# Four products at once at the start of a stage, and an embedding product over seven PSUM banks, in a four-layer transformer kernel on one core

## The chip, the core and the metric

One core of a Trainium2 chip runs the whole kernel. The metric is the device time of one execution in microseconds (us). It was read three times for the kernel before: 2039.0, 2040.15 and 2040.8 us, median 2040.15.

Five engines work side by side, each through its own queue in order: TensorE (PE; its weight loads are listed as PEld), VectorE (DVE), ScalarE (ACT), GpSimd (POOL) and SyncE (SP). They wait for each other by semaphores only. PE's results land in PSUM, eight banks of 128 x 512 float32.

## The reference, cut to what matters

Two transformer blocks of two layers each, on 256 tokens of width 1024; the second block puts 16 meta tokens in front (272 tokens). All weights are float32.

```python
def first_block(x, p, ...):
    for i in range(2):
        z = rmsnorm(x, norm_mix[i]) @ w_in[i]
        ...
        x = x + mix @ w_out[i]
        x = x + square(relu(rmsnorm(x, norm_mlp[i]) @ w_ff1[i])) @ w_ff2[i]
        gate = sigmoid(rmsnorm(x, norm_ple[i]) @ w_ple_gate[i])
        x = x + gate * (p[i] @ w_ple[i])
```

The second block has the same frame: a normalised input product with attention behind it, a product with `w_out`, and a multilayer perceptron (MLP) of 4096 columns. It has no embedding (`w_ple`) at its end.

## The kernel before, in words

**Layout.** The residual x lies transposed in SBUF: 8 chunks of 128 rows (features) by 256 or 272 tokens. A product of weights and activations fills one PSUM bank with 128 output features: 8 chunks times 3 passes, so 24 matmuls. The three passes are those of a split precision: every float32 operand is a high part (rounded to fp32r) and a low part (the rest), and a product is high x high, then low weights x high, then high weights x low activations. `three_passes` (line 940 has the matmul) gives the order: all chunks of pass 1, all of pass 2, all of pass 3. With `tail=2` it first does this for chunks 0 to 5 and then for chunks 6 and 7.

**Weights.** They come as 274 units of 128 x 2048, streamed by SP into three raw buffers. A unit holds two products of 24 matmuls (columns 0 to 127 and 128 to 255). It is split in two halves: ACT makes the high part (`hi`, line 1448), DVE (line 1850) and POOL (line 2283) share the low part. Three split slots exist. A unit is split two units ahead of its use, and its slot is free once the last product of the unit three before is done.

**Activations.** As soon as a chunk of x is final (`x_done`, DVE line 1924 for the residual additions, 1967 for the gated embedding), ACT squares it (line 1463) and makes the gain-scaled high part (1464), POOL or, for chunk 7, DVE (line 1861) adds the squares up, and DVE makes the low part (1868). The sum over all rows is a matmul with ones (`norm_sum`, line 1001); ACT turns it into 1/rms with a logarithm and an exponential (1426, 1428). Products run on the unnormalised chunks, and 1/rms is multiplied in when a bank is emptied (evacuated).

**Order.** `Plan` writes one list of slots by hand, and every engine's program walks through the same list, taking what is its own. `product` puts a product, then through `leave` its evacuation, the deferred steps of the product before, and the two half splits of the unit two ahead, one behind each product of a unit. So what DVE, ACT and POOL do is laid out one product behind PE. Three banks (`GB`, 0 to 2) rotate for the products; banks 3 to 7 (`SB_`, `TB_`, `YB_`) belong to the attention steps and to `norm_sum`.

**The stages that the change touches.** Each layer begins with input products ("kv" and "q01" of the first block, "cq" and "ckv" of the second, with a small `lambda_` matmul, line 1167, between those two). After attention the merged result is made into `mix` chunks (high parts by ACT, low parts by DVE for odd chunks and by POOL, line 2367, for even ones), and `w_out` gives 8 products that are added to x. The MLP's first matrix (`ff1`) gives 32 products over 16 units. Each of these is evacuated in a chain: DVE multiplies and clips (1920), ACT squares into the high part (1515), POOL squares again (2306), DVE subtracts (1958); the chain works through two buffers `tmp`. `ff2` follows with 8 products. In the first block the embedding gives 8 short products of 6 matmuls ("ple", copied out by DVE, 1927), and 8 gate products, whose chain is DVE (1933), ACT sigmoid (1521), DVE (1965, 1967), then the next layer's chunk. In front of an MLP of the first block stands `p_split`, which splits the embedding's input (ACT 1643, POOL 2372).

The first product of a stage has `tail=2` (in `w_out`, `ff1` and the gates the first product of every unit has it); `norm_sum` stands behind the stage's first product.

Of the kernel before, what the change touches and what calls it, by code (L numbers as in the profile page):

```python
# [19 lines left out]
ACT = mybir.ActivationFunctionType  # L20
# [6 lines left out]
KC = D // 128  # L27
# [397 lines left out]
class Plan:  # L425
# [16 lines left out]
    def take(self, slot):  # L442
        self.put(*slot)
        if slot[0] == "gate_end":
            _, layer, k = slot
            self.chunk(("in", layer + 1), k)

# [13 lines left out]

    def bank(self, p):
# [18 lines left out]

    def product(self, p, halves=(), deferred=(), ends=False):
        self.bank(p)
        self.put("product", p)
        if ends:
            self.unit_end[p.unit] = p.key
        if self.pending:
# [26 lines left out]
    def project_tokens(self, key, unit, act, evac, args, **how):  # L514

        for n, arg in enumerate(args):
            p = Product((*key, n), unit, act, evac, c=n, arg=arg, form="tokens", by="s", **how)
            self.product(p, (n,) if n < 2 else (), ends=n == len(args) - 1)
            self.fill()

    def mlp(self, layer, first, stage_after):

        for n in range(16):
            self.project(("ff1", layer, n), first + n, ("h", layer, ("mlp", layer)), "relu_squared", (2 * n, 2 * n + 1),
                         fresh=True, deferred="f_lo", stage=("mlp", layer))
# [21 lines left out]
    def first_layer(self, layer):  # L547
# [9 lines left out]
        for n in range(4):  # L557
            self.w1_to_come.append(("w1_load", layer, n // 2, n % 2))
        self.project(("kv", layer), u0, act, "rows", [0, 1], stage=stage, fresh=True)
        self.load_w1()  # L560
        normed("q01", u0 + 1, "zq", 0)
        self.put("z_sum", layer, 0)
        self.load_w1()
        normed("q23", u0 + 2, "zq", 2)
        self.put("z_sum", layer, 1)
        self.load_w1()
        normed("k", u0 + 3, "zk", 0)
        self.retention_ready = False
# [34 lines left out]
        for k in range(KC):  # L603
            self.put("mix", layer, k)
        for n in range(4):
            self.project(("w_out", layer, n), u0 + 26 + n, ("mix", layer, None), "residual", (2 * n, 2 * n + 1), fresh=True,
                         stage=("mlp", layer))
# [7 lines left out]
        for n in range(4):  # L615
            self.flush()
            for c in range(2):
                k = 2 * n + c
                p = Product(("ple_gate", layer, k), u + 1 + n, ("h2", layer, ("ple", layer)), "gated", c=c, arg=k,
                            stage=("ple", layer), tail=2 if c == 0 else 0)  # L620
                halves = {0: (0, 1)} if n == 3 else {0: (0,), 1: (1,)}
                self.product(p, halves.get(c, ()), [("gate_end", layer, k)], ends=c == 1)
        self.flush()
# [47 lines left out]
    def second_layer(self, layer):  # L671
# [78 lines left out]
        for k in range(KC):  # L750
            self.put("mix", layer, k)
        for n in range(4):
            self.project(("w_out", layer, n), u + n, ("mix", layer, None), "residual", (2 * n, 2 * n + 1), fresh=True,
                         stage=("mlp", layer))
        self.pending = ("mlp", layer)
# [136 lines left out]
def tensor_program(nc, m, s, plan):  # L892
# [38 lines left out]

    def three_passes(p, u, out, sides, start, stop, event):

        n = p.kcs
        passes = [(part, k) for ks in (range(n - p.tail), range(n - p.tail, n)) for part in range(3) for k in ks]
        for at, (part, k) in enumerate(passes):
# [4 lines left out]
                       skip_group_check=True)  # L941
        i.then_inc(*s.product(event))
# [4 lines left out]
    def product(p):  # L947
        layer, nt = p.act[1], p.nt
# [13 lines left out]

        if p.before:
            for signal, event in release(s, p.before):
                yield from pe.wait_ge(signal, event)
        out = {"weights": ps[:p.width, p.bank, :nt], "tokens": ps[:, p.bank, :256], "values": ps[:, p.bank, :]}[p.form]
        yield from three_passes(p, u, out, sides, True, True, p.key)

# [398 lines left out]
    def diff_norm(layer, h):  # L1367
# [5 lines left out]

    do = {"product": product, "ff2": ff2, "compress": compress, "norm_sum": norm_sum, "nsa_norm": nsa_norm, "nsa_gate": nsa_gate,
          "nsa_hidden": nsa_hidden, "nsa_second": nsa_second, "nsa_kc": nsa_kc, "nsa_scores": nsa_scores, "nsa_turn": nsa_turn,
# [42 lines left out]
def scalar_program(nc, m, s, plan):  # L1418
# [65 lines left out]
    def evac(p):  # L1484
# [27 lines left out]
        elif p.evac == "relu_squared":  # L1512
            layer, k = p.act[1], p.arg
            yield from act.wait_ge(s.evac_v, p.key)
            i = activation(m.act("f", layer)[0][:, k, :p.nt], m.tmp[:, k % 2, :p.nt], ACT.Square)  # L1515
            i.then_inc(*s.f_hi((layer, k)))
        elif p.evac == "gated":
# [323 lines left out]
def vector_program(nc, m, s, plan):  # L1841
# [49 lines left out]
    def evac(p):  # L1891
# [29 lines left out]
        elif p.evac == "residual":  # L1921
            x = m.x[:, p.arg, TOK2 - nt:]
            yield from vec.wait_ge(s.product, finished(p))
            tt(x, x, out, ALU.add).then_inc(*s.x_done((p.stage, p.arg)))  # L1924
        elif p.evac == "ple":
            yield from vec.wait_ge(s.product, p.key)
# [33 lines left out]

    def gate_end(layer, k):
        g, x = m.tmp[:, k % 2, :SEQ], m.x[:, k, META:]
        yield from vec.wait_ge(s.sigmoid, ("ple", layer, k))
        yield from vec.wait_ge(s.evac_v, ("ple", layer, k))
        tt(g, g, m.ple[:, k, :], ALU.mult).then_inc(*vec.stepped())
# [592 lines left out]
```

## Time and profile before

| what | value |
|---|---|
| three runs | 2039.0, 2040.15, 2040.8 us; median 2040.15 |
| the profiled execution | 2046.05 us, of which the profile's span is 2044.7 |
| PE busy | 1929.5 us, 94% of the span |
| DVE, ACT, POOL busy | 1232.2, 980.8, 1017.3 us |
| mean granted clock of TensorE | 0.980 of full speed |

The profile is of one execution. Each row of a timeline gives the start, the time taken by the instructions merged into it, the engine, the line, what it writes and reads, how many there are (x), and in brackets the idle time of the engine just before and what ended it. Engines overlap, so busy times do not add up to the span. A matmul's end is modelled; the distance between the starts of two rows is the safer measure of pace.

### The profile page before, as it was taken

The page shows a single profiled execution, that of the slowest core. Times are in us where ns is not written, and L with a number is a line of the kernel's source. Part 1 is how long each engine was busy: PE and PEld are TensorE (multiplying, and loading weights), DVE is VectorE, ACT ScalarE, POOL GpSimd, SP SyncE. Part 2 cuts the span into 40 slices and gives each one's busy share as a digit, 9 for nine tenths or more (in the row PEclk, how much of TensorE's full clock was granted, in tenths as well). Part 3 has the DMA queues.
Part 4 walks back from the last instruction along what each step waited for, and adds up shares of the span by engine and source line. Part 5 has one row for each costly group of instructions (what it writes and reads, how often), then busy time and mean ns, then how long its engine had stood idle before and what let it go on. Part 6 is the DMA issues. An engine that isn't in the chain of part 4 may idle for free.

```text
span 2044.7 us, 37031 instructions
## 1 busy us (share of the span) xinstructions
PE 1929.5 (94%) x15282; PEld 1811.1 (89%) x15282; DVE 1232.2 (60%) x1794; ACT 980.8 (48%) x1696; POOL 1017.3 (50%) x872
## 2 busy tenths in 40 slices
PE   5999999998999999998999999899999999899999
PEld 5879899998879899997989878899999888789999
DVE  5466677657465677656465546677545654467753
ACT  3554544435454544435554556444335555554442
POOL 4344766655343766654432323666545233356663
PEclk9999999999999999999999999999999999899999
DMA  7423444544513454553422322345444223234453
GB/s 294 166 83 141 148 171 170 194 181 174 216 64 139 151 184 181 189 186 117 152 104 83 124 83 104 143 167 186 165 162 148 104 85 122 83 124 165 177 194 124
DMA packets 46087, 304.09 MB, mean 149 GB/s; under 512 B 6368, under 2 KB 9184, under 8 KB 9696
## 3 DMA queue, kind: packets, MB, share of 16 engines
q1 hardware_dynamic: 41792, 290.59, 39.3%
q10 hardware_dynamic: 4128, 11.14, 1.5%
q8 instruction: 122, 2.00, 0.4%
q14 instruction: 45, 0.37, 0.1%
HBM read 300.10 MB, written 1.05 MB: 147 GB/s over the span
## 4 chain that ended last, share of the span: by engine, by line
PE 63%; DVE 13%; issue 9%; ACT 8%; POOL 6%; ACTq 1%; DVEq 0%; POOLq 0%
PE ps L940 52%; DVE units_lo L1850 3%; ACT units_hi L1448 3%; POOL tmp L2306 2%; PE ps L1326 2%; POOL units_lo L2283 2%; ACT e L1589 1%; PE ps L1295 1%; DVE h_lo L1868 1%; DVE tmp L1920 1%; PE ps L1242 1%; POOL merge L2310 1%; ACT ff_hi L1515 1%; DVE small L2044 1%; PE ps L1267 1%
## 5 line engine op out<-in xcount | busy, mean ns | idle before, releaser
L2283 POOL TENSOR_TENSOR units_lo<-raw_units,units_hi 128x448 fp32r<-128x448 f32 (+2 forms) x548 | 741.2, 1369 | 480.1 <-ACT units_hi L1448 479.8
L1448 ACT ACTIVATE units_hi<-raw_units 128x1024 fp32r<-128x1024 f32 (+2 forms) x548 | 557.8, 1039 | 181.3 <-PE ps L940 147.4
L1850 DVE TENSOR_TENSOR units_lo<-raw_units,units_hi 128x576 fp32r<-128x576 f32 (+2 forms) x548 | 598.8, 1104 | 71.4 <-ACT units_hi L1448 70.8
L940 PE MATMUL ps<-h_hi,units_hi 128*128 128x256 f32 (+1 forms) x2512 | 390.6, 293 | 27.5 <-ACT units_hi L1448 20.1
L940 PE MATMUL ps<-h_hi,units_lo 128*128 128x256 f32 (+1 forms) x2512 | 375.7, 287 | 14.6 <-DVE units_lo L1850 7.7
L940 PE MATMUL ps<-h_lo,units_hi 128*128 128x256 f32 (+1 forms) x2512 | 369.3, 284 | 10.1 <-DVE h_lo L1868 9.0
L940 PEld LDWEIGHTS ps<-h_hi,units_hi 128*128 128x128 f32 x2512 | 335.7, 191 | 45.8 <-ACT units_hi L1448 20.1
L940 PEld LDWEIGHTS ps<-h_hi,units_lo 128*128 128x128 f32 x2512 | 332.9, 191 | 24.5 <-DVE units_lo L1850 15.6
L940 PEld LDWEIGHTS ps<-h_lo,units_hi 128*128 128x128 f32 x2512 | 329.7, 189 | 13.0 <-DVE h_lo L1868 11.0
L2306 POOL TENSOR_TENSOR tmp<-tmp 128x256 f32<-128x256 f32 (+1 forms) x128 | 101.8, 796 | 145.8 <-ACT ff_hi L1515 145.8
L1958 DVE TENSOR_TENSOR ff_lo<-tmp,ff_hi 128x256 fp32r<-128x256 f32 (+1 forms) x128 | 114.7, 896 | 80.8 <-POOL tmp L2306 80.7
L1515 ACT ACTIVATE ff_hi<-tmp 128x256 fp32r<-128x256 f32 (+1 forms) x128 | 53.0, 414 | 216.7 <-DVE tmp L1920 216.7
L940 PE MATMUL ps<-ff_hi,units_lo 128*128 128x256 f32 (+1 forms) x1024 | 143.1, 282 | 0.9 <-DVE units_lo L1850 0.9
L940 PE MATMUL ps<-ff_hi,units_hi 128*128 128x256 f32 (+1 forms) x1024 | 142.3, 281 | 0.0
L940 PE MATMUL ps<-ff_lo,units_hi 128*128 128x256 f32 (+1 forms) x1024 | 142.2, 281 | 0.0
L1924 DVE TENSOR_TENSOR x_res<-x_res,ps 128x256 f32<-128x256 f32 (+1 forms) x64 | 27.1, 423 | 177.3 <-PE ps L940 177.3
L940 PEld LDWEIGHTS ps<-ff_hi,units_lo 128*128 128x128 f32 x1024 | 130.3, 188 | 2.1 <-DVE units_lo L1850 1.9
L2294 POOL TENSOR_TENSOR sums<-sums,sq 128x256 f32<-128x256 f32 (+1 forms) x57 | 53.6, 940 | 156.5 <-ACT sq L1463 155.0
L940 PEld LDWEIGHTS ps<-ff_lo,units_hi 128*128 128x128 f32 x1024 | 130.3, 188 | 0.0
L940 PEld LDWEIGHTS ps<-ff_hi,units_hi 128*128 128x128 f32 x1024 | 130.3, 188 | 0.0
L1463 ACT ACTIVATE sq<-x_res 128x256 f32<-128x256 f32 (+1 forms) x70 | 29.2, 417 | 112.1 <-DVE x_res L1924 106.3
L1426 ACT ACTIVATE rn<-ps,consts 128x256 f32<-128x256 f32 (+6 forms) x44 | 25.5, 579 | 75.6 <-PE ps L1159 14.9
(377 smaller groups left out, 2443.9 us busy)
## 6 DMA issues: line engine op xcount, KB each, us to landing
raw_units<-in_stream SPq DMA_DIRECT2D x274, 1024.0 KB, 4.8
w_k<-in_w ACTq DMA_DIRECT2D x4, 1024.0 KB, 6.7
w_v<-in_w ACTq DMA_DIRECT2D x4, 1024.0 KB, 14.1
consts<-in_consts SPq DMA_DIRECT2D x1, 1136.0 KB, 14.0
x_res<-in_x SPq DMA_DIRECT2D x1, 1024.0 KB, 6.0
out_x<-x_res SPq DMA_DIRECT2D x8, 128.0 KB, 5.2
consts<-in_consts ACTq DMA_DIRECT2D x1, 928.0 KB, 6.2
merge<-merge ACTq DMA_DIRECT2D x8, 68.2 KB, 2.1
```

Of the source, the lines that this page charges most:

```text
L940: i = matmul(out, stationary, moving, start=start and at == 0, stop=stop and at == len(passes) - 1, skip_group_check=True)
L1326: return matmul(out, stationary, moving, start=False, stop=True, skip_group_check=True)
L1426: activation(dst, sums, ACT.Ln, bias=bias, scale=factor / dim).then_inc(*act.stepped())
L1448: i = activation(m.hi[:, slot, cols], m.raw[:, u % NRAW, cols], ACT.Copy)
L1463: activation(squares, x, ACT.Square).then_inc(*s.squared((stage, k)))
L1515: i = activation(m.act("f", layer)[0][:, k, :p.nt], m.tmp[:, k % 2, :p.nt], ACT.Square)
L1850: i = tt(m.lo[:, slot, begin:cut], m.raw[:, u % NRAW, begin:cut], m.hi[:, slot, begin:cut].bitcast(F32), ALU.subtract)
L1924: tt(x, x, out, ALU.add).then_inc(*s.x_done((p.stage, p.arg)))
L1958: i = tt(low[:, k, :nt], m.tmp[:, k % 2, :nt], high[:, k, :nt].bitcast(F32), ALU.subtract)
L2283: i = tt(m.lo[:, slot, cut:end], m.raw[:, u % NRAW, cut:end], m.hi[:, slot, cut:end].bitcast(F32), ALU.subtract)
L2294: tt(cols, cols, m.sq[:, k % 2, :nt], ALU.add).then_inc(*s.sums_p((stage, k)))
L2306: tt(r, r, r, ALU.mult).then_inc(*s.squared_p((layer, p.arg)))
```

## The change

A new slot `opening` takes four products (two units) and works through them together: chunks 0 to 5 of all four, then `norm_sum`, then chunk 6 of all four, then chunk 7 of all four. It uses the banks 4, 6, 7 and 3 of the attention steps for them. The next unit's two halves are split during the opening, those of the unit after it behind its first two evacuations. All four evacuations stand behind the opening. Openings replace the first two units of the input products, of `w_out`, of `ff1` and of the gates: 14 in the program. In the second block `lambda` moves behind the four products. The 8 embedding products take banks 3, 4, 6, 7, 0, 1, 2 and 3 again, in turn copied out by DVE and by ACT.

```diff
-    def product(self, p, halves=(), deferred=(), ends=False):
-        self.bank(p)
+    def product(self, p, halves=(), deferred=(), ends=False, of_mixers=None):
+        self.bank(p, of_mixers)
         self.put("product", p)
...
+    def opening(self, first, second, deferred=None):
+        self.flush()
+        for p, bank in zip((*first, *second), (SB_ + 1, TB_ + 1, YB_, SB_)):
+            self.bank(p, bank)
+        self.put("opening", (*first, *second), self.pending)
+        for unit in (first, second):
+            self.unit_end[unit[-1].unit] = unit[-1].key
+        for half in range(2):
+            self.split(half)
+        self.flush()
         if self.pending:
             self.put("norm_sum", self.pending)
             self.pending = None
-        self.leave(p, halves, deferred)
+        for p in first:
+            self.leave(p, (p.c,), [(deferred, p)] if deferred else ())
+        for p in second:
+            self.leave(p, (), [(deferred, p)] if deferred else ())
...
-        self.project(("ple", layer), u, ("p", layer, None), "ple", list(range(KC)), kcs=2, fresh=True)
-        self.pending = ("ple", layer)
...
+        for k in range(KC):
+            p = Product(("ple", layer, k), u, ("p", layer, None), "ple", c=k, kcs=2, arg=k, by="vs"[k % 2])
+            self.product(p, {0: (0,), 4: (1,)}.get(k, ()), ends=k == KC - 1,
+                         of_mixers={0: SB_, 1: SB_ + 1, 2: TB_ + 1, 3: YB_, 7: SB_}.get(k))
...
+        self.opening(*gates[:2], deferred="gate_end")
...
-        self.project(("cq", layer), u0, act, "normed", [("c32", 0, 1.0), ("c32", 1, 1.0)], stage=stage, fresh=True)
+        self.opening([Product(("cq", layer, c), u0, act, "normed", c=c, arg=("c32", c, 1.0), stage=stage) for c in range(2)],
+                     [Product(("ckv", layer, c), u0 + 1, act, "normed", c=c, arg=(("c32", 2, 1.0), ("kr", 0, 1.0))[c], stage=stage,
+                              keys=True) for c in range(2)])
         self.put("lambda", layer)
-        self.project(("ckv", layer), u0 + 1, act, "normed", [("c32", 2, 1.0), ("kr", 0, 1.0)], stage=stage,
-                     keys=True)
...
+    def wait_bank(p):
+        if p.bank in free:
+            yield from wait_free(p.bank)
+            free[p.bank] = release(s, p)
+        elif p.before:
             for signal, event in release(s, p.before):
                 yield from pe.wait_ge(signal, event)
...
+    def opening(products, stage):
+        for p in products:
+            yield from wait_bank(p)
+        last = KC - 1
+        for chunks in (range(KC - 2), (KC - 2,), (last,)):
+            if last - 1 in chunks and stage:
+                yield from norm_sum(stage)
+            for p in products:
+                out, sides = operands(p)
+                yield from three_passes(p, p.unit, out, sides, 0 in chunks, last in chunks, p.key if last in chunks else None, chunks)
```

## Rows read from the trace of the kernel before

**Rows 1.** The page: the span, and section 1's line of PE.
```profile
span 2044.7 us, 37031 instructions
PE 1929.5 (94%) x15282; PEld 1811.1 (89%) x15282; DVE 1232.2 (60%) x1794; ACT 980.8 (48%) x1696; POOL 1017.3 (50%) x872
```

**Rows 2.** Waits of PE over the span: us in total, times, longest.
```profile
PE ps L940 <- POOL mix_lo L2367: 15.5, 5, 3.8
PE ps L940 <- DVE h_lo L1868: 9.0, 7, 1.7
PE ps L940 <- DVE ple L1927: 8.9, 2, 4.5
PE ps L940 <- ACT h_hi L1464: 7.0, 4, 2.4
PE ps L1167 <- DVE lam_sums L2108: 2.5, 2, 1.3
```

**Rows 3.** Stretches: length, busy PE, PEld, DVE, ACT, POOL (x), clock, DMA, GB/s.
```profile
250.30:255.20 4.90, 4.90 (x46) 4.90 (x45) 4.05 (x6) 2.88 (x7) 4.10 (x4) 1.00 0.59 214
...
260.70:264.00 3.30, 3.30 (x18) 3.27 (x17) 1.47 (x2) 2.26 (x4) 1.04 (x2) 0.56 0.64 166
```

**Rows 4.** Timeline of layer 0, `w_out`: its stall, and additions of chunks 3 and 5.
```profile
231.88 2.35 PE L940 MATMUL ps<-mix_lo,units_hi 128*128 128x256 f32 x6 [3.76 <-POOL mix_lo L2367]
...
244.57 0.42 DVE L1924 TENSOR_TENSOR x_res<-x_res,ps 128x256 f32<-128x256 f32 x1 [1.10 <-PE ps L940]
...
250.01 0.42 DVE L1924 TENSOR_TENSOR x_res<-x_res,ps 128x256 f32<-128x256 f32 x1 [1.10 <-PE ps L940]
```

**Rows 5.** Timeline of layer 0, from the first `ff1` matmul on.
```profile
255.25 0.87 PE L940 MATMUL ps<-h_hi,units_hi 128*128 128x256 f32 x6
...
258.41 1.44 POOL L2372 TENSOR_TENSOR p_lo<-p_raw,p_hi 128x512 fp32r<-128x512 f32 x1 [1.02 <-ACT p_hi L1643]
...
260.19 0.39 PE L940 MATMUL ps<-h_lo,units_hi 128*128 128x256 f32 x1 [1.69 <-DVE h_lo L1868]
...
270.85 0.86 PE L940 MATMUL ps<-h_hi,units_hi 128*128 128x256 f32 x6
```

**Rows 6.** Timeline of layer 0: one unit of `ff1`, DVE and POOL, and the next evacuations.
```profile
276.36 0.74 DVE L1920 SCALAR_TENSOR_TENSOR tmp<-ps,rs 128x256 f32<-128x256 f32 x2
277.30 0.61 POOL L2306 TENSOR_TENSOR tmp<-tmp 128x256 f32<-128x256 f32 x1 [1.48 <-ACT ff_hi L1515]
277.94 0.43 DVE L1958 TENSOR_TENSOR ff_lo<-tmp,ff_hi 128x256 fp32r<-128x256 f32 x1 [0.84 <-POOL tmp L2306]
278.29 0.75 DVE L1850 TENSOR_TENSOR units_lo<-raw_units,units_hi 128x576 fp32r<-128x576 f32 x1
...
279.47 2.44 POOL L2283 TENSOR_TENSOR units_lo<-raw_units,units_hi 128x448 fp32r<-128x448 f32 x2
...
282.45 0.74 DVE L1920 SCALAR_TENSOR_TENSOR tmp<-ps,rs 128x256 f32<-128x256 f32 x2
```

**Rows 7.** Timeline of layer 0: embedding, gates, and the last chunk of x.
```profile
445.79 0.40 PE L940 MATMUL ps<-p_hi,units_hi 128*128 128x256 f32 x2
...
452.19 0.74 DVE L1927 COPY ple<-ps 128x256 f32<-128x256 f32 x2
452.65 0.80 PE L940 MATMUL ps<-p_hi,units_hi 128*128 128x256 f32 x2 [4.41 <-DVE ple L1927]
...
469.20 0.87 PE L940 MATMUL ps<-h_hi,units_hi 128*128 128x256 f32 x6
...
487.97 1.23 DVE L1967 TENSOR_TENSOR x_res<-x_res,tmp 128x256 f32<-128x256 f32 x1
```

**Rows 8.** Timeline: layer 1's fifth input product; layer 2's last chunk and fifth product.
```profile
503.27 1.10 PE L940 MATMUL ps<-h_hi,units_hi 128*128 128x256 f32 x8
...
951.05 0.83 DVE L1967 TENSOR_TENSOR x_res<-x_res,tmp 128x256 f32<-128x256 f32 x1
...
969.73 1.16 PE L940 MATMUL ps<-h_hi,units_hi 128*128 128x272 f32 x8
```

More of the change, by code:

```diff
@@ L444, in take @@
         if slot[0] == "gate_end":
-            _, layer, k = slot
-            self.chunk(("in", layer + 1), k)
+            p = slot[1]
+            self.chunk(("in", p.act[1] + 1), p.arg)
     def chunk(self, stage, k):
@@ L458, in split, with bank @@
             self.next_unit += half
-    def bank(self, p):
+    def bank(self, p, of_mixers=None):
+        if of_mixers is not None:
+            p.bank = of_mixers
+            return
         p.bank = GB[self.next_bank % len(GB)]
@@ L519, in project_tokens, with output @@
             self.fill()
-    def mlp(self, layer, first, stage_after):
-        for n in range(16):
-            self.project(("ff1", layer, n), first + n, ("h", layer, ("mlp", layer)), "relu_squared", (2 * n, 2 * n + 1),
-                         fresh=True, deferred="f_lo", stage=("mlp", layer))
+    def output(self, layer, first):
+        stage, act = ("mlp", layer), ("mix", layer, None)
+        self.opening(*([Product(("w_out", layer, n, c), first + n, act, "residual", c=c, arg=2 * n + c, stage=stage)
+                        for c in range(2)] for n in range(2)))
+        for n in range(2, 4):
+            self.project(("w_out", layer, n), first + n, act, "residual", (2 * n, 2 * n + 1), fresh=True, stage=stage)
+    def mlp(self, layer, first, stage_after):
+        stage, act = ("mlp", layer), ("h", layer, ("mlp", layer))
+        self.opening(*([Product(("ff1", layer, n, c), first + n, act, "relu_squared", c=c, arg=2 * n + c, stage=stage)
+                        for c in range(2)] for n in range(2)), deferred="f_lo")
+        for n in range(2, 16):
+            self.project(("ff1", layer, n), first + n, act, "relu_squared", (2 * n, 2 * n + 1), fresh=True, deferred="f_lo",
+                         stage=stage)
         self.flush()
@@ L558, in first_layer @@
             self.w1_to_come.append(("w1_load", layer, n // 2, n % 2))
-        self.project(("kv", layer), u0, act, "rows", [0, 1], stage=stage, fresh=True)
+        self.opening([Product(("kv", layer, c), u0, act, "rows", c=c, arg=c, stage=stage) for c in range(2)],
+                     [Product(("q01", layer, c), u0 + 1, act, "normed", c=c, arg=("zq", c, 1.0), stage=stage) for c in range(2)])
         self.load_w1()
-        normed("q01", u0 + 1, "zq", 0)
+        normed("q23", u0 + 2, "zq", 2)
         self.put("z_sum", layer, 0)
         self.load_w1()
-        normed("q23", u0 + 2, "zq", 2)
+        normed("k", u0 + 3, "zk", 0)
         self.put("z_sum", layer, 1)
         self.load_w1()
-        normed("k", u0 + 3, "zk", 0)
         self.retention_ready = False
@@ L604, in first_layer @@
             self.put("mix", layer, k)
-        for n in range(4):
-            self.project(("w_out", layer, n), u0 + 26 + n, ("mix", layer, None), "residual", (2 * n, 2 * n + 1), fresh=True,
-                         stage=("mlp", layer))
+        self.output(layer, u0 + 26)
         self.pending = ("mlp", layer)
@@ L751, in second_layer @@
             self.put("mix", layer, k)
-        for n in range(4):
-            self.project(("w_out", layer, n), u + n, ("mix", layer, None), "residual", (2 * n, 2 * n + 1), fresh=True,
-                         stage=("mlp", layer))
+        self.output(layer, u)
         self.pending = ("mlp", layer)
@@ L930, in wait_act, with three_passes @@
             yield from pe.wait_ge(s.act_lo_p if low else s.act_hi, event)
-    def three_passes(p, u, out, sides, start, stop, event):
+    def three_passes(p, u, out, sides, start, stop, event, chunks=None):
         n = p.kcs
-        passes = [(part, k) for ks in (range(n - p.tail), range(n - p.tail, n)) for part in range(3) for k in ks]
+        split = (range(n - p.tail), range(n - p.tail, n)) if chunks is None else (chunks,)
+        passes = [(part, k) for ks in split for part in range(3) for k in ks]
         for at, (part, k) in enumerate(passes):
@@ L941, in three_passes, with operands @@
                        skip_group_check=True)
-        i.then_inc(*s.product(event))
+        if event is not None:
+            i.then_inc(*s.product(event))
     def weights(u, kcs, low):
         return (m.hi, m.lo)[low][:, u % NSPL, :unit_columns(u)].rearrange("p (k c) -> p k c", k=kcs)
-    def product(p):
+    def operands(p):
         layer, nt = p.act[1], p.nt
@@ L1372, in diff_norm @@
         free[TB_] = [(s.rms_made, ("o", layer, h))]
-    do = {"product": product, "ff2": ff2, "compress": compress, "norm_sum": norm_sum, "nsa_norm": nsa_norm, "nsa_gate": nsa_gate,
+    do = {"product": product, "opening": opening, "ff2": ff2, "compress": compress, "nsa_norm": nsa_norm, "nsa_gate": nsa_gate,
           "nsa_hidden": nsa_hidden, "nsa_second": nsa_second, "nsa_kc": nsa_kc, "nsa_scores": nsa_scores, "nsa_turn": nsa_turn,
@@ L1516, in evac @@
             i.then_inc(*s.f_hi((layer, k)))
+        elif p.evac == "ple" and p.by == "s":
+            yield from act.wait_ge(s.product, p.key)
+            activation(m.ple[:, p.arg, :], ps[:, p.bank, :p.nt], ACT.Copy).then_inc(*s.evac_s(p.key))
         elif p.evac == "gated":
@@ L1924, in evac @@
             tt(x, x, out, ALU.add).then_inc(*s.x_done((p.stage, p.arg)))
-        elif p.evac == "ple":
+        elif p.evac == "ple" and p.by == "v":
             yield from vec.wait_ge(s.product, p.key)
@@ L1959, in f_lo, with gate_end @@
         i.then_inc(*s.f_lo((layer, k)))
-    def gate_end(layer, k):
+    def gate_end(p):
+        layer, k = p.act[1], p.arg
         g, x = m.tmp[:, k % 2, :SEQ], m.x[:, k, META:]
         yield from vec.wait_ge(s.sigmoid, ("ple", layer, k))
-        yield from vec.wait_ge(s.evac_v, ("ple", layer, k))
+        yield from vec.wait_ge(s.evac_s if k % 2 else s.evac_v, ("ple", layer, k))
         tt(g, g, m.ple[:, k, :], ALU.mult).then_inc(*vec.stepped())
```

22 lines of the change are left out of this document (13 added, 9 removed).

## The prediction

> **What bounds the kernel now.** I read the page first. PE is busy for 94% of the span [rows 1], so at most the rest can come from idle time; a busy PE may still be slow. The list of PE's waits says where that idle time is: `mix_lo` ends 15.5 us of it, `h_lo` 9.0, the embedding's copies 8.9, `h_hi` 7.0, and the small lambda product 2.5 [rows 2]. These are few, long waits at the starts of stages. Then the stretches: before the MLP of layer 0 PE has its full clock (1.00, the 2.4 GHz level), and just behind the wait of 1.69 us there the granted clock is 0.56 for 3.3 us, that is mostly 1.2 GHz [rows 3, 5]. So a wait costs its length and about 3.3 x 0.44 = 1.5 us more. That is the prize. Last the timeline, to see who sets the pace behind each start. In a running `ff1` the evacuations of one unit begin at 276.36 and of the next at 282.45, 6.09 us apart, while PE needs 5.44 us for two products where nothing holds it [rows 4, 6]. Within that unit POOL's squaring takes 0.61, DVE's subtraction 0.43, DVE's low part 0.75 (each twice in a unit) and POOL's two low parts 2.44: 2 x (0.61 + 0.43 + 0.75) + 2.44 = 6.02 us. The two engines behave as if they took turns, and together they, not PE, are the pace of `ff1`.
>
> The Trainium skill, "SBUF — State Buffer", section "Who interferes with whom", has this as a rule: a VectorE instruction with two SBUF inputs and a GpSimd instruction that reads SBUF hold a shared port pair for a whole instruction, and the other one blocks. Here the trace agrees in `ff1` (6.02 of 6.09). The rule speaks against the change, for idle time removed from PE is worth nothing where this pair is late; without it I would let each MLP keep PE's whole prize, 1.69 + 1.5 = 3.2 us, four times.
>
> **The change part by part.** No matmul is added or removed; order, banks and waits move. I price a product at 5.44 / 2 = 2.72 us, four at 10.9, one matmul at 0.113, and `norm_sum` at 0.5 (an estimate: of the 15.6 us that `ff1`'s first four products take [rows 5], 10.9 are products, 1.69 wait, 1.5 clock, and 1.5 are left for it and the rest).
>
> *w_out, four times.* The first product's third pass still wants `mix_lo` of chunks 0 to 5, and no other product is put ahead of that pass. The wait of 3.76 us [rows 4] stays: gain 0. But the first four additions to x, which were spread, now all come when the opening ends, at about 244.4, where chunk 3's addition stands now [rows 4]. Behind them on DVE and POOL queue the squares' sums and low parts of eight chunks and the low weights of three units, before PE can go on in `ff1`. That backlog is the wait that the change adds.
>
> *ff1, four times.* PE comes to it 10.9 us after the opening of `w_out`, at 255.25 as before. It wants the second unit's low weights after 42 matmuls, 4.8 us later, at 260.0. When are they there? A unit's worth (two chunks, one split) took at most 5.44 us [rows 4]. The backlog is three splits and four pairs of chunks: at least three such units, 16.3 us, at most four, 21.8. A split alone is 2 x 0.75 + 2.44 = 3.94 [rows 6], so I take 21.8 - 3.94 = 17.8, near the lower end because the missing piece is the larger one. From 244.0 that is 261.8, and the embedding's split in POOL's queue ahead of it (1.44 [rows 5]) makes 263.2: a wait of 3.2 us, between 0.3 and 5.8. With 1.0 for the clock the four products end at 255.25 + 10.9 + 0.5 + 3.2 + 1.0 = 270.85, just where the fifth begins now [rows 5]. Then four evacuations at once: 4 x (0.43 + 0.61) and a split of 3.94 are 8.1 us of the pair. They begin some 0.5 us before that end, so the fifth is evacuated at 278.4, now at 276.36 [rows 6]. As the pair sets the pace from there on, I count -2.0 us per MLP. At the ends: with a wait of 0.3 and no clock loss 274.5, a gain of 1.9; with 5.8 and 1.5 of clock 281.5, a loss of 5.1. The second block has no embedding split, before or after, and gets the same price. Four MLPs: -8.0, from +7.6 to -20.4.
>
> *Embedding and gates, twice.* The banks remove the wait of 4.41 us behind the third product, but the eighth needs bank 3 again, and DVE's copies start at 452.19 however early PE is, behind splits [rows 7]. Seven products of six matmuls end at 445.8 + 4.8 = 450.5; PE waits till 452.6, runs the eighth at the low clock (1.4), and the opening waits for ACT's copy of it (0.4 with its signals 0.7): 454.7. Four gates with 0.5 and 0.7 of clock end at 466.8 instead of 469.20 [rows 7]. PE is 2.4 us early, but does it help? The four gates left need 10.9 us, to 480.1, and yet the last chunk is final only at 487.97 + 1.23 = 489.2 [rows 7]: DVE, ACT and POOL are 9 us behind. Now their first gate comes some 4 to 5 us later, and one split (3.94) is done before it. I count 0; the ends are +2.4, if they follow PE, and -4.5.
>
> *Input products.* Layer 1's first four end at 503.27 [rows 8], 14.1 us after the last chunk. Now at least `norm_sum` and 24 matmuls follow it, with the square, the high part and the sum ahead: 1.7 + 0.5 + 2.7 = 4.9. At most it stays 14.1. Between: the second unit's low weights queue behind the last gates, so that 54 matmuls (6.1) and 0.5 follow about 1 us after the last chunk, and I add 1.5 for the clock: 9.1. Gain 5.0, between 0 and 9.2. Layer 2's four end 969.73 - 951.88 = 17.9 us behind its last chunk [rows 8]; now 9.1 + 0.7 (272 columns) = 9.8. Then the lambda product, moved behind them: PE's next work waits for DVE, which has four evacuations (1.5 [rows 6]) and a split (3.94) ahead of it, 4.5 us after the opening. With 1.0 for the clock, 15.3: gain 2.5, between 0 and 6. Layer 3 has the same wait for lambda (1.3 before [rows 2], now 4.5 and 1.0), and saves a wait for `h_lo` (about 1.3, 9.0 / 7 [rows 2]) with its 1.5 of clock: -1.0, between -3 and +2. Layer 0 waits for weights, not for chunks: 0, between -1 and +1.
>
> **Sum.** -8.0 + 0 + 5.0 + 2.5 - 1.0 = -1.5: the profiled execution of 2046.05 us would take 2047.55. The median of the runs shown is 2040.15, 5.9 below that execution, so I say 2041.7. Nothing that moves by under 0.2% (4.1 us) can be told from no change; this cannot.
>
> **The rivals.** *Faster: the backlog is absorbed.* If the pair works through the three units in 16.3 us, each MLP gains 1.9: 7.6 + 6.5 = 14, 2026 us, with half of it 2033. For it: the pair is idle while `w_out`'s opening waits and could overlap more than in `ff1`. Against: 6.02 of 6.09. *Much faster: PE's clock.* All waits for `h_lo`, `ple` and `h_hi` (24.9 [rows 2]) go and 1.5 us of clock at some nine of the starts: 38 us, 2002. It needs DVE and POOL to follow PE everywhere; the row of 6.09 says no. The Trainium skill, "TensorE: Matmul & The Clock Gate", section "HAM oscillation — how this bites in real kernels", advises to order work so that PE does not wait between blocks and stays at full rate; by it this is the case to expect. *Slower: the burst behind w_out.* Its place is the second unit of `ff1`; the price is 5.1 us per MLP, 20.4 - 6.5 = 14, 2054 us. It decides from the point where the low weights come more than 17.8 us after the opening. For it: DVE's queue is in order, and an evacuation that waits for ACT holds up the split behind it. That the change does not do what it says I leave out: the order is written by hand.
>
> **How the numbers follow.** Forecast 0.36 (within 0.2%, 2036.1 to 2044.2), backlog absorbed 0.30, clock 0.04, burst 0.30. So faster 0.34, same 0.36, slower 0.30. The range 2027 to 2054 leaves out the clock case and the outer parts of the other two, together about 0.2.
>
> **What would show it.** Right: no wait for `h_lo` at a start of `ff1`, but one for `units_lo` of its second unit of some 2 to 3 us; the fifth evacuation of `ff1` later after chunk 3 of `w_out` than 31.8 us; `mix_lo`'s 15.5 unchanged; the embedding's wait about 2 us before the eighth product; layer 1's fifth input product about 9 us after the last chunk; lambda's waits 4 us and more. Wrong: no such wait for `units_lo`, or a unit of `ff1` under 6.0 us.

## The result, and the profile after

The changed kernel takes 2053.86 us (median of four runs, 2053.24 to 2058.16); the kernel before, run beside it, 2040.47 (2039.0 to 2041.01). The ratio is 1.0058, with a 95% interval of 1.0032 to 1.0083: slower, by about 12 us. The two profiled executions are only 7.2 us apart, since that of before took 2046.05 and lies 5.6 above its median; so what follows compares stages, not whole traces.

The page has PE 7 us less busy than in [rows 1], in a span that is longer:

```profile
span 2051.9 us, 37019 instructions
...
PE 1922.6 (94%) x15282; PEld 1803.3 (88%) x15282; DVE 1231.4 (60%) x1786; ACT 982.6 (48%) x1704; POOL 1026.7 (50%) x872
```

So PE lost time by standing idle. Its waits after (us in all, times, longest):

```profile
PE ps L972 <- DVE units_lo L1906: 22.7, 47, 2.9
...
PE ps L972 <- POOL mix_lo L2424: 17.5, 10, 3.9
PE ps L972 <- POOL units_lo L2340: 11.6, 13, 2.3
PE ps L1220 <- DVE lam_sums L2165: 7.6, 2, 3.8
...
PE ps L972 <- DVE ple L1983: 3.4, 2, 1.7
```

And the two waits of the kernel before that [rows 2] does not have:

```profile
PE ps L940 <- DVE units_lo L1850: 8.6, 35, 0.8
...
PE ps L940 <- POOL units_lo L2283: 6.6, 8, 1.8
```

The waits for `h_lo` and `h_hi` (9.0 and 7.0 in [rows 2]) are all but gone and the embedding's has shrunk, as they should. Low weights take their place: 34.3 us instead of 15.2. The small lambda product waits 7.6 instead of 2.5, and the wait for `mix_lo` is still there.

The timeline of layer 0, from the stall in `w_out` to the sixth evacuation of `ff1` (the counterpart of [rows 4 to 6]), is the place to read the loss:

```profile
229.06 1.19 PE L972 MATMUL ps<-mix_hi,units_hi 128*128 128x256 f32 x6
...
234.72 1.66 PE L972 MATMUL ps<-mix_lo,units_hi 128*128 128x256 f32 x4 [3.79 <-POOL mix_lo L2424]
...
246.56 0.76 DVE L1980 TENSOR_TENSOR x_res<-x_res,ps 128x256 f32<-128x256 f32 x2 [9.21 <-PE ps L972]
...
259.03 0.86 PE L972 MATMUL ps<-h_hi,units_hi 128*128 128x256 f32 x6
...
259.68 0.74 DVE L1980 TENSOR_TENSOR x_res<-x_res,ps 128x256 f32<-128x256 f32 x2
...
260.90 0.95 PE L972 MATMUL ps<-h_hi,units_lo 128*128 128x256 f32 x6 [1.01 <-POOL units_lo L2340]
...
267.56 0.98 PE L972 MATMUL ps<-h_hi,units_lo 128*128 128x256 f32 x6 [2.16 <-DVE units_lo L1906]
...
273.66 0.78 DVE L1976 SCALAR_TENSOR_TENSOR tmp<-ps,rs 128x256 f32<-128x256 f32 x2 [2.90 <-PE ps L972]
...
274.52 0.86 PE L972 MATMUL ps<-h_hi,units_hi 128*128 128x256 f32 x6
...
281.46 0.75 DVE L1976 SCALAR_TENSOR_TENSOR tmp<-ps,rs 128x256 f32<-128x256 f32 x2
...
287.56 0.74 DVE L1976 SCALAR_TENSOR_TENSOR tmp<-ps,rs 128x256 f32<-128x256 f32 x2
```

DVE stands idle for 9.21 us before the first two additions to x, then has four to make at once and is never level again: the last two additions of `w_out` come together, behind a split. PE waits 1.01 + 2.16 us for low weights where it used to wait 1.69 for `h_lo`. From the fifth evacuation on (281.46, 287.56) the period is 6.1 us, as before.

One number sums up a whole MLP: the time from the first matmul of `w_out` to the fifth evacuation of `ff1`. Behind it `ff1` ends some 78.3 us later (80.1 in layer 2, with its 272 columns) in the kernel before, after, and in every experiment below that leaves the work of a unit alone. Worked out from the timelines of PE and DVE, in us, with the ratio of the whole kernel's time to before:

| kernel | first addition, layer 0 | fifth evacuation, layers 0 to 3 | w_out + ff1, four layers | ratio |
|---|---|---|---|---|
| before | 9.31 | 50.13, 49.66, 50.66, 49.32 | 514.9 | 1 |
| after | 17.50 | 52.40, 54.80, 55.89, 54.05 | 532.3 | 1.0058 |
| neither opening | 9.19 | 49.37, 50.21, 50.74, 49.95 | 515.4 | 0.9974 |
| ff1's opening alone | 9.20 | 50.33, 49.55, 51.88, 50.66 | 517.6 | 0.9978 |
| w_out's opening alone | 18.24 | 52.25, 51.54, 54.88, 52.87 | 526.8 | 1.0036 |
| w_out hidden, together | 11.98 | 45.98, 47.47, 48.70, 47.95 | 505.2 | 0.9937 |
| w_out staggered | 9.56 | 43.88, 43.85, 45.36, 44.30 | 492.5 | 0.9878 |

(The last five rows are the experiments; they keep the change outside the MLPs, and the last two have no opening in `ff1`.) The MLPs cost 17.4 us; the rest of the change earns about 5.

### The profile page after: what moved, and what is told of

It is laid out like the page before. It is cut to its first block, busy times and chain, and to the rows that moved or that the text cites. A ratio compares the mean times of both kernels' runs of the same rounds, so it can differ in the third digit from the quotient of the medians.

```text
span 2051.9 us, 37019 instructions
## 1 busy us (share of the span) xinstructions
PE 1922.6 (94%) x15282; PEld 1803.3 (88%) x15282; DVE 1231.4 (60%) x1786; ACT 982.6 (48%) x1704; POOL 1026.7 (50%) x872
## 4 chain that ended last, share of the span: by engine, by line
PE 57%; DVE 13%; issue 10%; ACT 10%; POOL 8%; DMA 1%; ACTq 1%; DVEq 0%; POOLq 0%; SPq 0%
PE ps L972 47%; ACT units_hi L1501 4%; DVE units_lo L1906 4%; POOL tmp L2363 3%; POOL units_lo L2340 2%; PE ps L1379 2%; ACT e L1645 1%; PE ps L1348 1%; DVE h_lo L1924 1%; DMA raw_units<-in_stream 1%; DVE tmp L1976 1%; ACT ff_hi L1568 1%; POOL merge L2367 1%; PE ps L1295 1%; DVE small L2101 1%
## 5 line engine op out<-in xcount | busy, mean ns | idle before, releaser
L972 PE MATMUL ps<-h_hi,units_hi 128*128 128x256 f32 (+1 forms) x2512 | 398.9, 292 | 27.6 <-ACT units_hi L1501 21.4
L972 PE MATMUL ps<-h_hi,units_lo 128*128 128x256 f32 (+1 forms) x2512 | 386.9, 288 | 32.3 <-DVE units_lo L1906 21.9
L972 PE MATMUL ps<-h_lo,units_hi 128*128 128x256 f32 (+1 forms) x2512 | 379.0, 284 | 0.9 <-POOL h_lo L2415 0.9
L972 PEld LDWEIGHTS ps<-h_lo,units_hi 128*128 128x128 f32 x2512 | 335.5, 190 | 1.5 <-POOL h_lo L2415 1.3
L972 PE MATMUL ps<-mix_lo,units_hi 128*128 128x256 f32 (+1 forms) x256 | 49.0, 307 | 17.6 <-POOL mix_lo L2424 17.5
```

What stands on the lines that cost most here:

```text
L972: i = matmul(out, stationary, moving, start=start and at == 0, stop=stop and at == len(passes) - 1, skip_group_check=True)
```

## The experiments

**Both MLP openings undone.**

```diff
-        self.opening(... "w_out" ...)
-        for n in range(2, 4):
+        for n in range(4):
             self.project(("w_out", layer, n), ...)
...
-        self.opening(... "ff1" ..., deferred="f_lo")
-        for n in range(2, 16):
+        for n in range(16):
             self.project(("ff1", layer, n), ...)
```

> Both openings of the MLP are undone (w_out and ff1 as before); inputs, gates, embedding as changed. By the stages of the two traces the four w_out stages cost 5.3 us and the four ff1 stages 12.0, in sum 17.3. Theory (the burst of evacuations in the MLPs is the whole loss): 2053.9 - 17.3 = 2036.6, a little faster than before (ratio about 0.998). Rival (the loss sits in the moved lambda product and in layer 0's input, and the MLP's later starts are only shifted): the time stays above 2048.

Measured: ratio 0.9974 (0.9961 to 0.9988), as the theory had it. The loss is all in the MLPs.

**w_out's opening undone, ff1's kept.** The first half of that diff.

> Only the opening of w_out is undone; ff1 keeps its own. Theory (the burst behind w_out makes the second unit's low weights late): chunk 7's addition and the splits come when they came before, the low weights of the second unit are there 261.7 - 255.25 = 6.4 us after ff1's start and wanted after 4.8, so a wait of 1.7 instead of 3.2, and the fifth evacuation at about 276.6 instead of 276.36: a loss of 0.3 per MLP, so about 2038 in all. Rival (ff1's own opening costs it): only w_out's 5.3 come back, 2048 to 2049.

Measured: 0.9978 (0.9963 to 0.9993), 2036 on the scale of before. One opening undone gives back what both did. PE's wait at the second unit is down to 1.23, from 2.16:

```profile
263.40 0.98 PE L970 MATMUL ps<-h_hi,units_lo 128*128 128x256 f32 x6 [1.23 <-DVE units_lo L1904]
```

So `ff1`'s own opening, without the one of `w_out` in front, is all but harmless and earns nothing: 0.0004 between this kernel and the one without it, less than the intervals (2.2 us by the stages in the table).

**ff1's opening undone, w_out's kept.** The second half.

> Only the opening of ff1 is undone; w_out keeps its own. Theory (burst behind w_out): w_out's 1.3 per MLP stay, and the low weights of ff1's second unit still come about 8.4 us after ff1's start but are wanted 6.1 us after it, so a wait of 1 to 2 us remains: 2.5 to 3 per MLP, 2046 to 2049. Rival (ff1's own opening costs it): only w_out's 5.3 remain, 2042.

Measured: 1.0036 (1.0022 to 1.0051), so `w_out`'s opening alone costs 0.0062, some 13 us. The time is the theory's, its wait is not: in layer 0 PE waits in `ff1`'s first product, once for low weights and twice for `h_lo`, and not at the second unit.

```profile
258.65 0.95 PE L974 MATMUL ps<-h_hi,units_lo 128*128 128x256 f32 x6 [0.82 <-POOL units_lo L2342]
...
261.59 0.39 PE L974 MATMUL ps<-h_lo,units_hi 128*128 128x256 f32 x1 [0.58 <-DVE h_lo L1926]
263.66 0.39 PE L974 MATMUL ps<-h_lo,units_hi 128*128 128x256 f32 x1 [1.69 <-DVE h_lo L1926]
```

With neither opening only the last of the three is there. DVE and POOL are late here too; which of their results PE meets first depends on its own order. `ff1`'s opening is not harmless behind this one: with both, the stages take 532.3 us, with `w_out`'s alone 526.8 (ratios 1.0058 and 1.0036, whose intervals overlap).

**w_out staggered.** What in that opening costs? Four products could still be opened at once, but in an order that hides the wait and finishes them one by one. `ff1` has no opening here.

```diff
-        self.opening(... "w_out" ...)
+        self.opening(... "w_out" ..., kind="staggered")
...
+    def staggered(products, _):
+        for p in products:
+            yield from wait_bank(p)
+        early, late = range(KC - 2), range(KC - 2, KC)
+        for p in products:
+            out, sides = operands(p)
+            yield from three_passes(p, p.unit, out, sides, True, False, None, early, range(2))
+        for p in products:
+            out, sides = operands(p)
+            yield from three_passes(p, p.unit, out, sides, False, False, None, early, range(2, 3))
+            yield from three_passes(p, p.unit, out, sides, False, True, p.key, late)
```

> w_out opened in another order (ff1 as before, the rest as changed): passes one and two of chunks 0 to 5 of all four products first, 48 matmuls (5.4 us) that hide the wait for mix_lo, and then one product after the other is finished, so that the additions to x come 1.4 us apart and not at once. It holds the same two weight units and four banks as long as the changed kernel does. Theory (the loss is the idle time of DVE and POOL before the four additions, and the burst behind them): the loss of some 12 us of the opening goes, and of the 7.2 us per w_out that the wait and the low clock take (244.37 - 226.23 - 10.9) a part stays: 5 to 20 us faster than without an opening in the MLP, ratio to before 0.988 to 0.995. Rival (it costs because two of three weight units are held till its end, so the splits are late): as slow as with ff1's opening undone alone, ratio 1.003 or more.

Measured: 0.9878 (0.9865 to 0.9891), 2018.68 us: 20 us faster than with no opening in the MLP, at the top of the range. The rival (two weight units held) falls. The timeline of layer 0, where `w_out` starts at 225.37:

```profile
230.30 0.95 PE L974 MATMUL ps<-mix_hi,units_lo 128*128 128x256 f32 x6 [0.91 <-POOL units_lo L2354]
...
234.39 1.19 PE L974 MATMUL ps<-mix_lo,units_hi 128*128 128x256 f32 x8 [0.24 <-POOL mix_lo L2438]
...
234.93 0.42 DVE L1994 TENSOR_TENSOR x_res<-x_res,ps 128x256 f32<-128x256 f32 x1 [1.19 <-PE ps L974]
236.29 0.42 DVE L1994 TENSOR_TENSOR x_res<-x_res,ps 128x256 f32<-128x256 f32 x1 [0.94 <-PE ps L974]
...
238.06 0.41 DVE L1994 TENSOR_TENSOR x_res<-x_res,ps 128x256 f32<-128x256 f32 x1
```

The stall of 3.79 is down to 0.24 (and 0.91 for low weights), and DVE gets its additions one at a time. Now the stretches of `w_out` (length, busy PE, PEld, DVE, ACT, POOL, the granted clock, DMA, GB/s), before:

```profile
226.23:255.25 29.02, 25.15 (x194) 24.26 (x193) 19.10 (x25) 12.56 (x25) 21.40 (x21) 0.88 0.38 142
```

after:

```profile
229.06:259.03 29.97, 25.14 (x194) 23.97 (x193) 18.30 (x24) 11.59 (x22) 19.71 (x19) 0.89 0.39 138
```

and staggered:

```profile
225.37:249.69 24.32, 23.07 (x194) 22.29 (x193) 19.21 (x25) 12.59 (x25) 21.95 (x21) 1.00 0.46 172
```

The clock goes from 0.88 to 1.00, and the stage is 4.7 us shorter than before.

**Hidden, but ending together.** The staggered order does two things; this kernel does only the first.

```diff
             yield from three_passes(p, p.unit, out, sides, False, False, None, early, range(2, 3))
-            yield from three_passes(p, p.unit, out, sides, False, True, p.key, late)
+        for k in late:
+            for p in products:
+                out, sides = operands(p)
+                yield from three_passes(p, p.unit, out, sides, False, k == KC - 1, p.key if k == KC - 1 else None, range(k, k + 1))
```

> The staggered w_out with one difference: the wait for mix_lo is hidden as there, but the four products end together, chunk 6 and then chunk 7 of all four, as in the changed kernel. Tells the two halves of the staggered order apart. Theory (the evacuations that come at once are what costs, since DVE and POOL stand idle before them): the first addition comes about 2.3 us later than in the staggered kernel (237.2 instead of 234.93), all four at once, and what follows on DVE and POOL is as much later: 9 us and more in the four MLPs, ratio 0.992 to 0.998. Rival (the gain of the staggered kernel is all PE's hidden wait and clock, how the products end does not matter): 0.988, within 0.002 of it.

Measured: 0.9937 (0.9918 to 0.9957), 0.0059 or 12 us slower than staggered. Its stretch of `w_out` and DVE's first additions:

```profile
227.38:252.01 24.63, 23.08 (x195) 22.40 (x193) 18.44 (x24) 11.53 (x21) 19.89 (x20) 1.00 0.46 167
```

```profile
239.36 0.76 DVE L1997 TENSOR_TENSOR x_res<-x_res,ps 128x256 f32<-128x256 f32 x2 [3.73 <-PE ps L974]
```

PE's `w_out` is as good as the staggered one, 24.63 against 24.32 us and a clock of 1.00. What differs is DVE's idle time before the additions, 3.73 against 1.19. The fifth evacuations are 2.1 to 3.7 us later, 12.7 in all: the whole difference in time. The burst costs what it was said to cost, in an order that hides the wait; hiding the wait alone earns 0.0037, about 7.5 us, against no opening.

**Lambda later.** Both MLP openings undone, and

```diff
-        self.put("lambda", layer)
+        self.put("lambda_sums", layer)
...
         normed("sbq0", u0 + 2, "sbq", 0, 0.125)
+        self.put("lambda", layer)
         normed("sbq1", u0 + 3, "sbq", 2, 0.125)
+        self.put("lambda_rest", layer)
```

> No opening in w_out and ff1; lambda's matmul one unit later, behind the first sbq unit, and DVE's last part of it two units later. PE's two waits for lambda's sums (7.6 us in all) go. If PE sets the pace there, 7.6 us and some 2 for the clock: 9 to 10 us faster than without this edit, ratio to before about 0.993. Rival: DVE is 4 to 5 us behind PE there anyway, so PE waits as long at the next weights or banks, and the time stays within 2 us, ratio about 0.997.

Measured: 0.9929 (0.9916 to 0.9942), 0.0045 or 9 us faster than without the edit: PE sets the pace there. In the changed kernel the wait (timeline of PE, layer 2) reads

```profile
965.36 0.38 PE L1220 MATMUL ps<-lam_sums,consts 128*128 128x2 f32 x2 [3.79 <-DVE lam_sums L2165]
```

and the stretch behind it, in the columns of the stretches above,

```profile
965.30:970.20 4.90, 4.84 (x27) 4.85 (x28) 0.39 (x3) 2.71 (x5) 1.15 (x1) 0.66 0.64 214
```

so a clock of 0.66 for 4.9 us. With the matmul one unit later there is no wait, and the products that followed it have a clock of 1.00:

```profile
958.20:965.20 7.00, 7.00 (x55) 6.86 (x54) 4.51 (x8) 4.09 (x6) 4.47 (x3) 1.00 0.32 105
```

**Embedding and gates alone.** Inputs, `lambda`, `w_out` and `ff1` as before.

```diff
-        self.opening([Product(("kv", ...
+        self.project(("kv", layer), u0, act, "rows", [0, 1], stage=stage, fresh=True)
...
-        self.opening([Product(("cq", ...
+        self.project(("cq", layer), u0, act, "normed", [("c32", 0, 1.0), ("c32", 1, 1.0)], stage=stage, fresh=True)
```

> Of the whole change only the embedding's banks and the gates' opening are left; inputs, lambda, w_out and ff1 as before. The embedding stage is 3.1 and 4.4 us shorter in the changed kernel's trace. If PE's gain there is kept: 7 us faster than before (ratio 0.9965), and the openings of the inputs with the moved lambda then give about 1.7 us more than nothing (0.9974 was measured with both, so they would cost some 2 us). If the gates are paced by DVE, ACT and POOL as forecast (0, between +4.8 and -9.0 for the two): ratio 0.999 to 1.001, and the inputs earn the 5 us.

Measured: 0.9984 (0.9971 to 0.9997), a gain of 3.3 us, between the two cases. The openings of the inputs, with lambda as the change has it, add 0.0010: not to be told from nothing.

**A lighter pair.** In both of these POOL's second square in `ff1` covers 16 columns, which leaves out most of the low part of the hidden layer; the first has no opening in the MLP, the second that of `ff1`.

```diff
-            tt(r, r, r, ALU.mult).then_inc(*s.squared_p((layer, p.arg)))
+            tt(r[:, :16], r[:, :16], r[:, :16], ALU.mult).then_inc(*s.squared_p((layer, p.arg)))
```

> POOL's square in ff1 covers only 16 columns, so most of the low part of the MLP's hidden layer is left out; no opening in w_out and ff1. POOL's square falls from 0.61 us to about 0.1, so the pair needs about 5.0 us per unit and PE 5.6. Theory (DVE and POOL set the pace of ff1): 64 units by 0.47 us, 25 to 30 us faster than with the whole square. Rival (PE sets it): under 5 us.

Measured: 0.989 (0.9876 to 0.9904), 0.0084 or 17 us faster than with the whole square. The unit falls from 6.1 to 5.63 us, PE's own pace:

```profile
293.52 0.22 POOL L2363 TENSOR_TENSOR tmp<-tmp 128x16 f32<-128x16 f32 x1 [1.48 <-ACT ff_hi L1568]
...
293.74 0.42 DVE L1976 SCALAR_TENSOR_TENSOR tmp<-ps,rs 128x256 f32<-128x256 f32 x1 [0.75 <-PE ps L972]
...
299.37 0.42 DVE L1976 SCALAR_TENSOR_TENSOR tmp<-ps,rs 128x256 f32<-128x256 f32 x1 [0.75 <-PE ps L972]
```

DVE now waits for PE. The expectation of 25 to 30 counted all 64 units; layer 2, whose 272 columns cost PE more, goes only from 6.22 to 6.01, and in the other layers `ff1`'s end comes 4.2 us sooner after the fifth evacuation (74.1 instead of 78.3 in layer 0).

> The same short square, with ff1's opening (not w_out's). Theory (ff1's opening earned nothing because the pair sets the pace behind it): with the pair lighter PE keeps what the opening gives it, the wait for h_lo and the low clock behind it, 3.2 us per MLP less a wait of some 1.7 for the second unit's low weights: 4 to 13 us faster than the light kernel without it. Rival (the opening earns nothing because PE itself waits as long for the second unit's low weights): within 3 us of it or slower.

Measured: 0.9839 (0.9823 to 0.9855), 0.0051 or 10 us faster than the light kernel without it. With the whole square the same opening was worth nothing. `w_out` and `ff1` account for 6.1 of the 10 (499.7 to 493.6 us); where the rest lies is open.

**The parts put together.** Staggered `w_out`, lambda later, layer 0's input as before; without and with `ff1`'s opening.

> w_out finished one product after another, lambda one unit later, layer 0's input as before, ff1 without an opening; embedding, gates and the inputs of layers 1 to 3 as changed. If the gains add: 0.9878 (staggered w_out) - 0.0045 (lambda, 0.9929 against 0.9974) - 0.001 (2.2 us of layer 0's input) = 0.982. Rival (they are the same idle time counted twice): 0.986 or more.

> The same with ff1's opening as in the changed kernel. Theory (DVE and POOL set the pace of ff1, so its opening earns nothing): within 0.0025 of the kernel without it, rather slower (0.982 to 0.985). Rival (ff1's opening was only spoilt by the late second unit behind w_out's burst, and now earns PE's 3.2 us less 1.7, four times): 6 us faster, 0.979.

Measured: 0.9824 (0.9802 to 0.9846) and 0.9832 (0.981 to 0.9854). The gains add, and `ff1`'s opening earns nothing even without the burst in front of it.

**The square on ACT.** The second of these, with the square taken off POOL:

```diff
             i.then_inc(*s.f_hi((layer, k)))
+            r = m.tmp[:, k % 2, :p.nt]
+            activation(r, r, ACT.Square).then_inc(*s.squared_p((layer, k)))
...
-            tt(r, r, r, ALU.mult).then_inc(*s.squared_p((layer, p.arg)))
```

> The fastest kernels' edits with ff1's opening, and ff1's second square made by ACT instead of POOL; nothing is left out. ACT is busy for about half of a unit of ff1 (2 x (0.42 + 1.05) of 6.09 us) and gets 2 x 0.42 more. Theory (POOL and DVE set the pace of ff1): as with the short square, 1.4% faster than with POOL's (0.9839 against 0.9978), 0.969 in all, and a unit of ff1 takes PE's 5.6 us instead of 6.09. Rival (ACT's chain of two squares and two high parts becomes the new pace): 0.98 or more.

Measured: 0.9719 (0.9695 to 0.9743), 1989.05 us, the fastest of all: 57 us under before, and 0.0113 or 23 us under the same kernel with POOL's square. A unit takes 5.75 us, from one pair of evacuations to the next (timeline of DVE):

```profile
290.69 0.74 DVE L2007 SCALAR_TENSOR_TENSOR tmp<-ps,rs 128x256 f32<-128x256 f32 x2
...
292.84 0.76 DVE L1937 TENSOR_TENSOR units_lo<-raw_units,units_hi 128x576 fp32r<-128x576 f32 x1 [0.53 <-ACT units_hi L1530]
...
296.44 0.74 DVE L2007 SCALAR_TENSOR_TENSOR tmp<-ps,rs 128x256 f32<-128x256 f32 x2
```

That is 0.13 above PE's 5.62, and DVE now has a wait of 0.53 for ACT's high weights in each unit: a part of the rival is true, and the ratio lies between the two.

## Where the prediction was right and where it was wrong

The forecast was 2041.7 us, no change that could be told. The kernel takes 2053.86, 12 us more, at the very end of the range (2027 to 2054), and where the slower rival (0.30) had put it. The sum missed in three places: `w_out`, the MLPs of the other layers, and the inputs with lambda. What was measured adds up: 17.4 lost in the MLPs, 3.3 earned by embedding and gates, about 2 by the inputs make the 12 that are lost.

**What bounds the kernel: right.** The forecast rested on DVE and POOL, not PE, setting the pace of `ff1` [rows 6]. The lighter square and the square on ACT show it: take 0.4 us per product or the whole square off POOL, and the unit goes to PE's pace or near it (5.62, not the 5.44 that the prediction read from `w_out`). They don't tell apart two ways in which the square can hold DVE up: DVE waits for its result (0.84 and 0.51 in the unit of [rows 6]), and the two engines get in each other's way. The second is to be seen in the instructions of that unit. DVE's subtraction takes 0.43 and its low part 0.75 [rows 6]; the second of each, beside POOL's two low parts, take

```profile
279.54 1.36 DVE L1958 TENSOR_TENSOR ff_lo<-tmp,ff_hi 128x256 fp32r<-128x256 f32 x1 [0.51 <-POOL tmp L2306]
280.83 1.70 DVE L1850 TENSOR_TENSOR units_lo<-raw_units,units_hi 128x576 fp32r<-128x576 f32 x1
```

The Trainium skill, "SBUF — State Buffer", section "Who interferes with whom", has a two-input instruction of VectorE and a reading one of GpSimd block each other. The trace agrees: 1.36 and 1.70 against 0.43 and 0.75.

**The ff1 term in layer 0: right in sum, in part by luck.** Forecast: a wait of 3.2 at the second unit, the four products done 15.6 us after the start, the fifth evacuation 278.4 - 255.25 = 23.15 after it. Measured: 1.01 at the first unit's low weights and 2.16 at the second's, 15.49 and 22.43. The forecast charged 1.0 for the clock, which stayed at 1.00, and 1.44 for POOL's embedding split, which its upper end of 5.8 left out.

**The same price for the other layers: wrong.** "The second block has no embedding split, before or after, and gets the same price" is one step that failed. The kernel before was 1.7 to 1.9 us quicker there from `ff1`'s start to the fifth evacuation (19.42 and 19.19 in layers 2 and 3, 21.11 in layer 0), but the changed one was not (23.42 and 23.07, against 22.43). The step took the 1.5 us of low clock, read in layer 0 [rows 3], for a price of every such wait. Behind the wait for `h_lo` the clock of the kernel before was 0.66 over 5 us in layers 0 and 1, and 1.00 in layers 2 and 3, so there the opening had no clock to give back. The missing split is not the reason: layer 0 of the kernel with neither opening has the split and the same wait of 1.69, and with a clock of 1.00 it takes 19.55. The stretches of 5 us behind that wait, layers 0 and 2 of the kernel before:

```profile
260.19:265.19 5.00, 5.00 (x27) 4.95 (x28) 1.98 (x2) 2.26 (x4) 1.55 (x2) 0.66 0.66 210
1316.16:1321.16 5.00, 5.00 (x38) 4.92 (x39) 2.16 (x5) 2.93 (x6) 0.76 (x2) 1.00 0.61 211
```

and layer 0 with neither opening:

```profile
260.34:265.34 5.00, 5.00 (x41) 4.95 (x42) 3.32 (x5) 3.15 (x6) 1.95 (x3) 1.00 0.60 208
```

Nor was POOL's embedding split in the way of the second unit, as the forecast had it: that wait ends with DVE's low weights in all four layers, and it is longer where there is no split (2.79 and 2.94, against 2.16). In layer 1 of the changed kernel the clock was 0.89 over the stretch up to the first evacuations, where layer 0 kept 1.00. `ff1` costs 12.0 us in the four layers, not 8.0.

**w_out at nothing: wrong, and the larger share of the miss in the MLPs.** "The wait of 3.76 us stays: gain 0" was right about the wait and took its end for the end of the matter. The stage got longer by 0.95, 2.3, 1.2 and 0.85 us, 5.3 in all: further small waits for `mix_lo` (10 instead of 5), another for `units_lo` behind the opening in three layers (0.52, 0.47, 0.24), and a clock that stays low as before (0.89 in all four; before 0.88, 0.94, 0.89 and 0.89). Together 17.4 us instead of 8.0 in the MLPs.

**Embedding and gates: 0 forecast, 3.3 earned.** Read step by step it came out well: a wait before the eighth product (1.71, forecast about 2), the opening 8.69 us after the first product (forecast 8.9), the four gates done after 20.20 (21.0, before 23.41).

```profile
454.74 0.50 PE L972 MATMUL ps<-p_hi,units_hi 128*128 128x256 f32 x2 [1.71 <-DVE ple L1983]
...
456.48 0.94 PE L972 MATMUL ps<-h_hi,units_hi 128*128 128x256 f32 x6 [0.78 <-ACT ple L1572]
...
467.99 1.11 PE L972 MATMUL ps<-h_hi,units_hi 128*128 128x256 f32 x8
...
488.42 0.84 DVE L2024 TENSOR_TENSOR x_res<-x_res,tmp 128x256 f32<-128x256 f32 x1
...
499.08 1.10 PE L972 MATMUL ps<-h_hi,units_hi 128*128 128x256 f32 x8
```

The last chunk comes 41.5 us after the first product instead of 43.4: the engines behind followed PE in part.

**Inputs: the gain was there, and lambda took it.** Layer 1's fifth product comes 9.8 us after the last chunk (forecast 9.1, before 14.1), layer 2's 13.3 (forecast 15.3, before 17.9). Yet the inputs as a whole earned 2 us or nothing, not 6.5, and lambda one unit later alone was worth 9. I priced its wait at 4.5 and 1.0 for the clock; the wait was 3.79, and the clock behind it stayed at 0.66 for 4.9 us.

**The rivals.** The slower one gave 2054 and the kernel takes 2053.9, and undoing `w_out`'s opening confirms its place. Its price was partly luck: the wait in `ff1` was 3.2 to 3.8, not the 5.8 that its 5.1 us per MLP stood on; the rest came from `w_out` itself and, in layers 2 and 3, from a clock that the kernel before had not lost there. "Backlog absorbed" falls. The clock case was given 0.04 as the change stands, but its prize was real: the staggered kernel holds 1.00 in `w_out`. The Trainium skill, "TensorE: Matmul & The Clock Gate", section "HAM oscillation — how this bites in real kernels", advises, for a product with few rows, to order the work so that PE does not wait for data between its blocks and stays at full rate. The two orders of `w_out` show when that is worth following: both hold PE's clock at 1.00, and the one that ends its products together gives back 12 of the 20 us.

## What to carry to other kernels

Use the opening of several PSUM banks at once to hide a late operand: put the passes that don't need it first, for all banks, and then finish the banks one by one. Banks that end together hand their evacuations over in one burst, after a stretch in which the evacuating engines had nothing to do. Where those engines set the pace behind it, as here in `ff1`, that stretch is not made up for (12 of 20 us here). To price such a change, follow the first evacuation that runs at the steady period: all that came after moved with it here. And take a price in clock from every layer, not from one.

## What was not expected of the hardware

What a wait costs in clock can't be read from its length. The same wait of 1.69 us for `h_lo` had 0.66 behind it in one kernel and 1.00 in another, as shown above. Behind 3.76 us in `w_out` of the kernel before the clock was 0.70 for 9.1 us:

```profile
231.80:240.90 9.10, 8.95 (x54) 8.48 (x55) 2.50 (x6) 3.08 (x6) 3.08 (x5) 0.70 0.33 115
```

and over `ff1`'s start after the change it was 1.00 in layer 0 and 0.89 in layer 1, with the same waits of 1.01 and 2.16 us in them:

```profile
259.03:273.70 14.67, 11.51 (x94) 11.07 (x93) 9.96 (x11) 6.84 (x11) 9.26 (x8) 1.00 0.59 203
718.68:734.80 16.12, 12.95 (x93) 12.52 (x92) 9.90 (x10) 6.73 (x11) 9.55 (x8) 0.89 0.68 255
```

ACT took over POOL's square, 0.61 us [rows 6], in 0.40 (timeline of the fastest kernel):

```profile
297.21 0.40 ACT L1600 ACTIVATE tmp<-tmp 128x256 f32<-128x256 f32 x1
```
